# A complex state-space scan by quarters, with a two-level carry, split output products and cross products on POOL

### Which function is being tuned?

```python
def s5(u, s0_re, s0_im, lam_re, lam_im, log_dt, bmat_re, bmat_im, cmat_re, cmat_im, d_skip):
    ...
    xr = jnp.einsum('btgc,gpc->btgp', uf, bb_re)
    xi = jnp.einsum('btgc,gpc->btgp', uf, bb_im)
    ...
    sr, si = complex_scan(jnp.broadcast_to(ar, xr.shape), jnp.broadcast_to(ai, xr.shape), xr, xi)
    y = (jnp.einsum('btgp,gcp->btgc', sr, cmat_re.astype(F32))
         - jnp.einsum('btgp,gcp->btgc', si, cmat_im.astype(F32))
         + d_skip.astype(F32).reshape(G_C, GROUP_C) * uf)
    return y.reshape(B_, T, D_C), sr[:, -1], si[:, -1]

# in the layer
    u = h @ w_in_c[j].astype(dt_)
    y, sr, si = s5(u, ...)
    y = jax.nn.gelu(y).astype(dt_)
    mix = (y @ w_glu_v[j].astype(dt_)) * jax.nn.sigmoid(y @ w_glu_g[j].astype(dt_))
```

### What was edited?

The scan runs in four quarters, each started when its block inputs are copied; ACT makes all eight copies. The carry has two levels: three steps inside four groups of four chunk ends at a time, four steps between the groups by the 64th power of the poles, and one correction of all other ends. The products with the carried states no longer go through xs: PE multiplies the scanned blocks as soon as a quarter is scanned, and a second set of products takes the spread from a buffer of its own. POOL forms the cross products of the spread (real by imaginary parts), DVE the others and the sum. CT3 is built earlier on POOL, CT4 on DVE, apart from its zeros. The nine transposes of the final states, their copies and their stores move from ahead of the GLU to after its fourth body of eight. A block loses one column of padding (26 to 25).

```diff
-BLK = 2 + CH + NS
+BLK = 1 + CH + NS
-POWERS = (1, 2, 3, 4, 8, 12, 16)
+POWERS = (1, 2, 3, 4, 8, 12, 16, 32, 48)
 ...
 # ACT
-            for j in (0, 2, 4, 5, 6, 7):
+            for j in range(8):
                 e.wait_ge(x5, j + 1)
                 take_x(lambda to, x: sc.activation(to, x, ACT.Copy), j).then_inc(x5a, 1)
 ...
+            e.wait_ge(quarters, 1)
+            sc.activation(SCt[:, :, :, 0:PCH:4], SC[:, 0:PCH:4].rearrange("p c r q -> p r q c"), ACT.Copy).then_inc(fourth, 1)
 ...
+            with e.Fori(0, 4) as i:
+                glu(i)
             for s in range(9):
                 e.wait_ge(fs_t, s + 1)
                 sc.activation(io5o[:, s, :], BM[s % 2][0:2 * PAIRS, 0:P], ACT.Copy).then_inc(fs_c, 1)
 ...
 # POOL
+            for j0 in (0, 4):
+                first, second = (t[:, 0:16 * C5].rearrange("p (q c) -> p q c", c=C5) for t in (sq, ssq))
+                for r in range(2):
+                    times_power(gp, st, C0, 2, r, first, second, OF_C, j0, j0 + 4)
+                    st.then(into_blocks(gp, first, second, CT3[:, j0:j0 + 4, r, :]))
 ...
-            for n, to in ((3, CT3), (4, CT4)):
-                gp.memset(to[:], 0.0)
-                for r in range(2):
-                    times_power(gp, st, C0, n - 1, r, cpq[:, r, 0], cpq[:, r, 1], to)
-                for r in range(2):
-                    ins = into_blocks(gp, r, cpq[:, r, 0], cpq[:, r, 1], to)
+            gp.memset(CT4[:], 0.0).then_inc(ct4_zero, 1)
+            e.wait_ge(carried, 1)
+            e.wait_ge(fourth, 1)
+            e.wait_ge(kconv, 1)
+            for u in range(4):
+                q = slice(u * QUARTER, (u + 1) * QUARTER)
+                if u >= 2:
+                    e.wait_ge(spread5, u - 1)
+                full = [P, QUARTER, 3, CH]
                 for r in range(2):
+                    ins = gp.tensor_tensor(sq5[u % 2][:, r], AP5[:, 2 * r, 3:6, q].rearrange("p i q -> p q i").unsqueeze(3).to_broadcast(full),
+                                           SCt[:, 1 - r, q, 0:CH].unsqueeze(2).to_broadcast(full), ALU.mult)
+                ins.then_inc(cross5, 1)
 ...
 # DVE
+            for r in range(2):
+                times_power(v, st, C0, 3, r, cpq[:, r, 0], cpq[:, r, 1], OF_C)
+            e.wait_ge(ct4_zero, 1)
+            for r in range(2):
+                ins = into_blocks(v, cpq[:, r, 0], cpq[:, r, 1], CT4[:, :, r, :])
 ...
-            scan_half(0)
-            e.wait_ge(x5a, 6)
-            scan_half(1)
-            with e.Fori(0, PCH - 1) as i:
-                st.enter(i, 3)
-                end = lambda c: SC[:, ds(c, 1)].rearrange("p a r q -> p r (a q)")
-                v.tensor_tensor(cm5[:, 0], AP5[:, 1:2, 6, :].to_broadcast([P, 2, PAIRS]), end(i), ALU.mult)
-                st.then(v.tensor_tensor(cm5[:, 1, ::-1], AP5[:, 0::2, 6, :][:, ::-1], end(i), ALU.mult))
-                st.then(v.tensor_tensor(cm5[:, 0], cm5[:, 0], cm5[:, 1], ALU.add))
-                st.then(v.tensor_tensor(end(i + 1), end(i + 1), cm5[:, 0], ALU.add))
+            for u in range(4):
+                scan_quarter(u)
+            e.wait_ge(x5, 8)
+            group = SC[:, 1:PCH].rearrange("p (g m) r q -> p r g m q", m=4)
+            four = [P, 2, 4, PAIRS]
+            for m in range(1, 4):
+                complex_step(g0[:, :, 0], g1[:, :, 0], AP5[:, 1:2, 6, :].unsqueeze(2).to_broadcast(four),
+                             AP5[:, 0::2, 6, :].unsqueeze(2).to_broadcast(four), group[:, :, :, m - 1, :])
+                st.then(v.tensor_tensor(group[:, :, :, m, :], group[:, :, :, m, :], g0[:, :, 0], ALU.add))
+            for g in range(4):
+                complex_step(g0[:, :, 0, 0], g1[:, :, 0, 0], A64[:, 1:2, :].to_broadcast([P, 2, PAIRS]), A64[:, 0::2, :], SC[:, 4 * g])
+                ins = v.tensor_tensor(SC[:, 4 * g + 4], SC[:, 4 * g + 4], g0[:, :, 0, 0], ALU.add)
 ...
+            for r in range(2):
+                v.tensor_tensor(g0[:, r], by(1), enters(r), ALU.mult)
+                ins = v.tensor_tensor(g1[:, r], by(2 * r), enters(1 - r), ALU.mult)
+            st.then(ins)
+            st.then(v.tensor_tensor(flat(g0), flat(g0), flat(g1), ALU.add))
+            for r in range(2):
+                ins = v.tensor_tensor(SCt[:, r, :, 1:PCH].rearrange("p q (g m) -> p m g q", m=4)[:, 0:3],
+                                      SC[:, 1:PCH, r, :].rearrange("p (g m) q -> p m g q", m=4)[:, 0:3], g0[:, r], ALU.add)
+            ins.then_inc(carried, 1)
 ...
             def spread(u):
 ...
                 for r in range(2):
-                    v.tensor_tensor(sp5[:, r, 0], A(1), S(r), ALU.mult)
-                    ins = v.tensor_tensor(sp5[:, r, 1], A(2 * r), S(1 - r), ALU.mult)
+                    ins = v.tensor_tensor(slot[:, r, :, 0:3, :], A(1), S(r), ALU.mult)
                 st.then(ins)
-                for r in range(2):
-                    ins = v.tensor_tensor(sp5[:, r, 0], sp5[:, r, 0], sp5[:, r, 1], ALU.add)
-                st.then(ins)
-                for r in range(2):
-                    to = xs[:, r, q, 0:3 * BLK].rearrange("p q (i x) -> p i x q", x=BLK)[:, :, 2:2 + CH, :]
-                    ins = v.tensor_tensor(to, to, sp5[:, r, 0], ALU.add)
-                ins.then_inc(spread5, 1)
+                e.wait_ge(cross5, u + 1)
+                both = slot[:, :, :, 0:3, :].rearrange("p r q i c -> p (r q) i c")
+                v.tensor_tensor(both, both, sq5[u % 2].rearrange("p r q i c -> p (r q) i c"), ALU.add).then_inc(spread5, 1)
 ...
 # PE
+            for k in range(8):
+                if k % 2 == 0:
+                    e.wait_ge(scan5, k // 2 + 1)
+                for t in range(STEP):
+                    for r in range(2):
+                        for q in range(4):
+                            read_out(k, t, r, q, YB(k)[32 * q:32 * q + 32, t * XW:t * XW + 3 * BLK], xs[:, r, 4 * k + q, 0:3 * BLK], False)
             for k in range(8):
                 if k % 2 == 0:
                     e.wait_ge(spread5, k // 2 + 1)
 ...
-                            ins = pe.matmul(bank[(4 + k) % 8][32 * q:32 * q + 32, t * XW:(t + 1) * XW],
-                                            CTs5[t][:, k, r, 32 * q:32 * q + 32], xs[:, r, 4 * k + q, 0:XW], start=False,
-                                            stop=t == STEP - 1 and r == 1)
+                            out = YB(k)[32 * q:32 * q + 32, t * XW:(t + 1) * XW].rearrange("p (i x) -> p i x", x=BLK)[:, :, 1:PCH]
+                            ins = read_out(k, t, r, q, out, sp5[:, k // 2 % SPREAD_RING, r, 4 * (k % 2) + q],
+                                           t == STEP - 1 and r == 1)
                 ins.then_inc(y_made, 1)
 ...
+            with e.Fori(0, 4) as i:
+                glu(i)
             e.wait_ge(fin_made, 1)
             for s in range(9):
                 if s >= 2:
                     e.wait_ge(fs_c, s - 1)
                 pe.transpose(BM[s % 2][0:2 * PAIRS, 0:P], fin5[:, s].rearrange("p r q -> p (r q)"), ident[:]).then_inc(fs_t, 1)
-            e.wait_ge(act_lo, 16 + FFC + 8)
 ...
+            e.wait_ge(fs_c, 9)
```

More of the change, by code:

```diff
@@ L60 @@
 WOUT_BANK = (0, 1, 2, 4)
-YS_RING = 3
+YS_RING, SPREAD_RING = 3, 3
 BX_TURNED = [(0, 3), (1, 3), (2, 2), (3, 1)]
 BX_COPIED = [(1, 0), (2, 0), (2, 3), (3, 2)]
-POWERS = (1, 2, 3, 4, 8, 12, 16)
+POWERS = (1, 2, 3, 4, 8, 12, 16, 32, 48)
 COL = {}
@@ L231, in build @@
         cp, = union(at_u + 11424, ("cp", [P, PAIRS, C5]))
[L232 to L237, removed]
+        m0, m1 = union(0, ("m0", [P, 2, QUARTER * BLK]), ("m1", [P, 2, QUARTER * BLK]))
@@ new lines, in build @@
+        SCt, g0, g1 = union(8 * slot_bytes, ("SCt", [P, 2, PAIRS, PCH]), ("g0", [P, 2, 3, 4, PAIRS]), ("g1", [P, 2, 3, 4, PAIRS]))
+        ys5, = union(8 * slot_bytes + 4352, ("ys5", [P, YS_RING, T]))
+        CT3 = BX.rearrange("p r j n -> p (r j) n").rearrange("p (j r) n -> p j r n", r=2)
+        xs, CT4, SC, fin5 = union(at_h, ("xs", [P, 2, PAIRS, XW]), ("CT4", [P, 8, 2, P]), ("SC", [P, PCH, 2, PAIRS]),
+                                  ("fin5", [P, 1 + NS, 2, PAIRS]))
+        cpq, = union(at_h + 4 * (2 * PAIRS * XW + 16 * P), ("cpq", [P, 2, 2, PAIRS, C5]))
@@ L238, in build @@
+        io5o, = union(4 * 16 * P * STEP, ("io5o", [2 * PAIRS, 9, P]))
         U5, K5 = union(at_u, ("U5", [P, 8, STEP * XW]), ("K5", [P, STEP, 8, 2 * C5]))
+        sp5, = union(at_u, ("sp5", [P, SPREAD_RING, 2, QUARTER, 4, CH]))
+        sq5 = (union(at_u + 4 * 8 * STEP * XW, ("sq5a", [P, 2, QUARTER, 3, CH]))[0],
+               union(at_h + 4 * (2 * PAIRS * XW + 16 * P), ("sq5b", [P, 2, QUARTER, 3, CH]))[0])
         bp, bq = union(at_u + 4 * 8 * STEP * XW, ("bp", [P, PAIRS, C5]), ("bq", [P, PAIRS, C5]))
-        io5o, = union(at_u + 4096, ("io5o", [2 * PAIRS, 9, P]))
+        A64 = ncva.rearrange("p s r c -> p (s r c)")[:, 0:3 * PAIRS].rearrange("p (k q) -> p k q", k=3)
@@ L241, in build @@
         at_f = at_u + 18080
-        CT1, CT2, C0, B2, AP5, eye5, tw5 = union(
+        CT1, CT2, C0, B2, AP5, eye5 = union(
```

(208 more changed lines are left out.)

9 lines of the change are left out of this document (1 added, 8 removed).

### What did one profiled run look like?

The page is one execution under the profiler, slowest core; times in us unless marked ns, Lnnn a source line. Parts: engine busy times, 40 slices in busy tenths (PEclk is TensorE's granted clock), DMA queues, the critical chain, the costliest instruction groups (busy, mean ns, idle before and its releaser), DMA issues. The chain is left out here.

```text
span 2838.5 us, 53109 instructions
## 1 busy us (share of the span) xinstructions
PE 2742.9 (97%) x19433; PEld 2701.6 (95%) x19433; DVE 1603.1 (56%) x2651; ACT 1163.9 (41%) x1501; POOL 388.4 (14%) x508
## 2 busy tenths in 40 slices
PE   8999999999999999999999993999999999999997
PEld 7999999999999999999999983999999999999996
DVE  7656666555554455655555557665554555455554
ACT  5444445333433333435553332544433344334432
POOL 1333333221000000060002450210000000000011
PEclk9999999999999999999999997999999999999998
DMA  6444444456554545445444420545555554555543
GB/s 176 121 129 122 128 135 123 122 141 156 142 142 141 144 142 146 134 135 147 140 135 136 135 84 5 141 132 154 148 143 150 151 148 142 146 154 149 145 138 95
DMA packets 739209, 382.91 MB, mean 135 GB/s; under 512 B 13560, under 2 KB 734756, under 8 KB 739140
## 3 DMA queue, kind: packets, MB, share of 16 engines
q1 hardware_dynamic: 722352, 365.34, 45.4%
q10 hardware_dynamic: 14228, 9.31, 1.1%
q0 software_dynamic: 2560, 7.29, 1.0%
HBM read 373.31 MB, written 8.57 MB: 135 GB/s over the span
## 5 line engine op out<-in xcount | busy, mean ns | idle before, releaser
L973 DVE TENSOR_TENSOR wl<-raw,wh 128x1024 fp32r<-128x1024 f32 x708 | 894.3, 1264 | 925.4 <-ACT wh L477 924.8
L1499 PE MATMUL banks<-h,wh 128*128 128x336 f32 (+1 forms) x3648 | 1164.6, 319 | 9.2 <-DVE h L983 3.6
L1500 PE MATMUL banks<-h,wh 128*128 128x336 f32 (+1 forms) x3648 | 1152.1, 316 | 0.0
L1501 PE MATMUL banks<-h,wl 128*128 128x336 f32 (+1 forms) x3648 | 1149.7, 315 | 0.0
L477 ACT ACTIVATE wh<-raw 128x1024 fp32r<-128x1024 f32 x708 | 748.8, 1058 | 941.8 <-PE banks L1501 928.4
L1499 PEld LDWEIGHTS banks<-h,wh 128*128 128x128 f32 x3648 | 689.6, 189 | 14.0 <-issue 4.1
L1500 PEld LDWEIGHTS banks<-h,wh 128*128 128x128 f32 x3648 | 689.1, 189 | 3.3 <-issue 1.7
L1501 PEld LDWEIGHTS banks<-h,wl 128*128 128x128 f32 x3648 | 688.6, 189 | 0.0
L1499 PE MATMUL banks<-act,wh 128*128 128x336 f32 (+1 forms) x1888 | 598.6, 317 | 8.6 <-DVE GA L1073 3.2
L1500 PE MATMUL banks<-act,wh 128*128 128x336 f32 (+1 forms) x1888 | 594.7, 315 | 0.0
L1501 PE MATMUL banks<-act,wl 128*128 128x336 f32 (+1 forms) x1888 | 592.8, 314 | 0.0
(11 more groups left out here) (341 smaller groups left out, 1728.3 us busy)
## 6 DMA issues: line engine op xcount, KB each, us to landing
raw<-in_w_up SPq DMA_DIRECT2D x172, 512.0 KB, 4.0
raw<-in_w_gate SPq DMA_DIRECT2D x172, 512.0 KB, 3.9
raw<-in_w_down SPq DMA_DIRECT2D x160, 448.0 KB, 3.6
raw<-in_w_in_e SPq DMA_DIRECT2D x96, 512.0 KB, 3.8
raw<-in_w_out_e SPq DMA_DIRECT2D x32, 512.0 KB, 3.8
raw<-in_w_down SPq DMA_DIRECT2D x32, 512.0 KB, 3.8
raw<-in_w_in_c SPq DMA_DIRECT2D x16, 512.0 KB, 4.1
raw<-in_w_glu_v SPq DMA_DIRECT2D x16, 512.0 KB, 3.8
```

The source lines that it names most:

```text
L973: v.tensor_tensor(wl[:, j % RING, :], raw[:, j % RING, :], wh[:, j % RING, :].bitcast(F32), ALU.subtract) \
L1499: pe.matmul(out, whi, hi, start=first and k == 0, stop=False)
L1500: pe.matmul(out, whi, lo, start=False, stop=False)
L1501: ins = pe.matmul(out, wlo, hi, start=False, stop=last and k == kn - 1)
```

### How long did it take before?

| what | us |
|---|---|
| median of three runs | 2838.79 |
| the profiled execution, its own time | 2840.19 |
| its span in the trace | 2838.5 |
| PE busy, of the span | 2742.9 (97%) |
| DVE busy, of the span | 1603.1 (56%) |
| ACT busy, of the span | 1163.9 (41%) |
| POOL busy, of the span | 388.4 (14%) |
| 1690 to 1710: PE, DVE, POOL busy | 18.85, 19.69, 17.62 |
| 1710 to 1743: PE, DVE, POOL busy | 0.62, 23.13, 0.00 |
| 1743 to 1770: PE, DVE, POOL busy | 16.02, 22.42, 0.00 |
| 1770 to 1830: PE, DVE, POOL busy | 60.00, 34.40, 15.30 |

### Did it help?

The kernel needs nearly the same time, 0.36% less.

The changed kernel took 2826.0 us (median of five runs, 2822.62 to 2834.34) against 2838.79 us: a ratio of 0.9964, 95% interval 0.9946 to 0.9982, so 5 to 15 us saved. Its profiled execution, at 2834.34 us with a span of 2832.7 us, was the slowest of the five; stages are therefore measured from one event to the next inside a trace, not from the start of the span.

A forecast was written before the change was run, and what follows sets the result against it. It took VectorE's chain of scan, carry, spread and read-out to bound the kernel around the change. The first GLU tile about 19 us earlier, less about 8 us given back, nets 11 us saved: 2828 us, range 2819 to 2836.

The forecast's parts named there:

- Scan 5 us shorter: Recurrence scan: four quarters at about 6.9 us each, starting about when it did, ending some 5 us earlier.
- Carry 8 us shorter: Carry after the scan: sixteen dependent steps of 22.5 us become two levels taking about 14, 8 us saved.
- Spread 3 to 4 us shorter: Spread after the carry: no add into xs, half the products on POOL; 19.8 us becomes 16, 3 to 4 saved.
- 2 us from clearing the gap ahead of the GLU: Between spread and GLU: the nine state turns leave the gap, 2 us saved; products and GELU as long as before.
- 8 us lost at the turns' new place: After four GLU bodies: TensorE waits over 4 us for ScalarE, then some 3 us for nine turns; about 8 lost.

The follow-up runs named there:

- the repeat: The changed kernel run once more, unaltered, on the same chip as the other runs: 2826.97 us, ratio 0.9962 to the kernel before.

### Why was the prediction right, and which of its steps missed?

The forecast was 2828 us; 2826.0 us was measured, and 2826.97 in a second set. The main cause is that the serial chain of VectorE in the recurrence got shorter: from the last block of u to the first GLU matmul it took 91.0 us before and 70.5 (69.9 in the repeat) after. About half of that was given back at the new place of the nine transposes of the final states (the turns): with these put back ahead of the GLU, and all else changed, the way from the last block of u to the sixth GLU body was 8.0 to 10.1 us shorter, and the kernel took 2814.4 us.

- **Scan 5 us shorter: right in size, wrong in where it starts.** The expectation was that quarters run without POOL beside them take 6.9 us each. Four of these are 27.6 us, which would have saved only 3.9 of 31.5; they took 6.6, and the scan 26.4 us. But the scan was to start as early as before, with over half of CT4, some 5 us, on VectorE first, and it started 1.3 us later after the last block of u. That step failed. VectorE built all of CT4 but its zeros, 6.7 us of work, and in the middle of it stood 3.71 us for zeros that POOL could write only after CT3, and POOL's part of CT3 was itself slowed by VectorE's products for CT4 (one 256-element product took 1.18 us beside them and 0.62 alone).
- **Carry 8 us shorter: close, 9.3, but mostly for another reason.** The reason given, fewer dependent steps, was the smaller part; that the size nearly fitted was in part luck. In the kernel before, the same sixteen steps written out instead of looped took 14.6 us instead of 22.6, and the kernel 2830.92 us. The second level saved 1.3 us beyond that.
- **Spread 3 to 4 us shorter: mis-sized, 5.7.** Dropping the add into xs and its 1.7 us per quarter is what paid: four are 6.8 us, which leaves 13.0 of 19.8, though no run leaves out the add alone. The forecast of 16 us thus put the slowing of VectorE and POOL beside each other at some 3 us. The slowing is real, so moving half of the products to POOL did not help, but it was mis-sized: with all of them on VectorE the spread took 12.8 us instead of 14.1, 1.3 less, since the sum took 0.96 us alone and 1.54 beside POOL. The Trainium skill says of this, on the page "SBUF — State Buffer", section "SBUF: two separate sides", that VectorE and GpSimd take a shared pair of ports as an exclusive lock, a VectorE operation with two SBUF inputs only against a GpSimd one that reads SBUF. The traces agree: before the change, too, a 544-element product took 1.80 us next to POOL's reads and a sum of that size 0.73 next to its memset.
- **2 us from clearing the gap ahead of the GLU: right, 1.7.** With the turns put back into that gap in the changed kernel, the GLU started 2.7 us later after the last block of u.
- **8 us lost at the turns' new place: right as a wait, incomplete as a price.** No GLU matmul ran for 8.50 us, because two banks hold two turns and ScalarE copied them only after the fourth body's sigmoid and h (the input of what follows the GLU). The step that failed is that the wait was counted as the whole price. When the matmuls resumed, the granted clock was 0.50 for two to five microseconds in all three profiles with the turns moved, and the fifth body took 15.2 to 16.4 us; in the three without the stop it took 14.3. In the first profile the matmuls started 0.27 us apart there. On the Trainium skill's page "TensorE: Matmul & The Clock Gate", section "Wait — 56ns, not 53.3ns?", matmuls at the lower level start N / 1.2 GHz apart, which makes an estimated 268 ns for 322 columns; the trace agrees. The four bodies ahead of the stop took 59.6, 58.4 and 58.3 us with the turns moved and 56.9 with them put back, where the first 3 us were granted 1.00. This second part is not shown to come from the turns: in the kernel before they stood ahead of the GLU too, and its first 3 us were granted 0.52 and its four bodies took 58.15 us.

The sum came out close because the misses offset each other: 2 us too little for the spread and 1.3 for the carry, against 1.3 for the scan's start and 2.8 for the slower GLU bodies (1.5 in the first four, 1.3 in the fifth). That is luck in part, and so is a median within 2 us of the forecast where five runs of the changed kernel lay between 2822.62 and 2834.34.

### What carries over to other kernels?

Before giving a serial chain a cleverer algorithm, write its loop out: here that was most of the carry's gain, for one edit. Work moved off the critical path must be placed where the engine that serves it is free, not merely where the waiting engine has other work: a stop in a dense stage cost its length and then a slow restart. An elementwise operation handed to GpSimd beside VectorE has to be priced at the pace of both running together.

### What did the runs show of the hardware?

A hardware loop on VectorE added about 0.5 us to each turn of four small dependent operations: 1.42 us in the loop, 0.92 written out, with the operations themselves at 0.23 us in both. A stop of 8.5 us in the middle of dense matmuls cost more than itself: right after it, at a granted clock of 0.50, the matmuls started 0.27 us apart in the first profile, and 0.15 three microseconds later, at 1.00; the body that followed took 15.2 to 16.4 us in three profiles, where it took 14.3 without a stop. A GLU start at the lower level was seen in five of the six profiles, after a wait of TensorE and after transposes alike, so what ran just ahead of it doesn't tell the two cases apart here.
